# Value products ahead of the turn and of the newest scores, at the end of a group of heads in an attention pipeline

**Profile.** How to read it: one execution, slowest core, us unless ns; L and a number is a source line. 1 busy time by engine, 2 the same in 40 slices (tenths; PEclk the granted TensorE clock), 3 DMA queues, 4 the chain that set the end, 5 groups by cost and what they waited for, 6 DMA issues and landing times. The chain is left out here.

```text
span 2544.5 us, 39823 instructions
## 1 busy us (share of the span) xinstructions
PE 2298.4 (90%) x12759; PEld 1605.6 (63%) x12760; DVE 1861.3 (73%) x3380; ACT 1399.9 (55%) x1766; POOL 351.9 (14%) x254
## 2 busy tenths in 40 slices
PE   7997888888888957999999999999999999999993
PEld 5666555455555844677666667677667666667662
DVE  4342666677876666789887878899889887778883
ACT  4231444465654123576666656677667665556662
POOL 1110000000002211112112112121212112111211
PEclk9997999899998977999999999999999999999996
DMA  4001000000003524798878778889888877877974
GB/s 145 16 17 40 6 5 5 17 1 1 1 1 110 210 90 154 278 345 328 305 279 301 274 280 306 315 302 368 295 320 332 321 283 247 294 268 285 336 285 161
DMA packets 109750, 504.27 MB, mean 198 GB/s; under 512 B 12035, under 2 KB 21438, under 8 KB 75902
## 3 DMA queue, kind: packets, MB, share of 16 engines
q1 hardware_dynamic: 91358, 451.26, 46.1%
q0 software_dynamic: 16032, 43.92, 7.3%
q10 hardware_dynamic: 2304, 8.39, 0.8%
HBM read 467.22 MB, written 36.31 MB: 198 GB/s over the span
## 5 line engine op out<-in xcount | busy, mean ns | idle before, releaser
L1996 DVE TENSOR_TENSOR e_lo<-raw,e_hi 128x2048 fp32r<-128x2048 f32 x396 | 903.4, 2288 | 225.5 <-ACT e_hi L1917 224.3
L1917 ACT CAST e_hi<-raw 128x2048 fp32r<-128x2048 f32 x396 | 754.1, 1908 | 296.2 <-PE e_pU L1793 134.0
L1786 PE MATMUL e_pU<-e_hi,e_xhi 128*128 128x512 f32 x1056 | 313.3, 419 | 3.9 <-ACT e_hi L1917 3.8
L1786 PE MATMUL e_pU<-e_hi,e_xlo 128*128 128x512 f32 x1056 | 287.5, 394 | 0.0
L1793 PE MATMUL e_pU<-e_lo,e_xhi 128*128 128x512 f32 x1056 | 284.5, 391 | 0.0
L1786 PEld LDWEIGHTS e_pU<-e_hi,e_xhi 128*128 128x128 f32 x1056 | 186.0, 191 | 116.6 <-issue 65.0
L1786 PEld LDWEIGHTS e_pU<-e_hi,e_xlo 128*128 128x128 f32 x1056 | 201.3, 191 | 45.6
L1793 PEld LDWEIGHTS e_pU<-e_lo,e_xhi 128*128 128x128 f32 x1056 | 199.5, 189 | 43.1
L1729 POOL DMA_INDIRECT acc<-e_y,e_idx x33 | 62.6, 1897 | 916.7 <-ACT e_y L1940 916.7
L1786 PE MATMUL e_pD<-e_hi,e_hhi 128*128 128x512 f32 x528 | 159.4, 424 | 1.5 <-DVE e_hlo L2002 1.5
L1786 PE MATMUL e_pD<-e_hi,e_hlo 128*128 128x512 f32 x528 | 143.4, 393 | 0.0
(11 more groups left out here) (382 smaller groups left out, 3742.5 us busy)
## 6 DMA issues: line engine op xcount, KB each, us to landing
raw<-in_moe_w SPq DMA_DIRECT2D x396, 1024.0 KB, 7.8
x_t<-in_x SPq DMA_DIRECT2D x8, 512.0 KB, 3.4
raw<-in_w_out SPq DMA_DIRECT2D x8, 512.0 KB, 5.7
r_x<-in_x SPq DMA_DIRECT2D x8, 512.0 KB, 4.7
acc<-r_h ACTq DMA_DIRECT2D x8, 512.0 KB, 5.3
hn<-r_hn ACTq DMA_DIRECT2D x8, 512.0 KB, 4.5
f_h<-acc SPq DMA_DIRECT2D x8, 512.0 KB, 8.0
out<-f_o SPq DMA_DIRECT2D x8, 512.0 KB, 4.1
```

Source lines behind the costliest of these rows:

```text
L1786: last = T.matmul(bank(out, b), a[:, k, :], hi[sl][:, c0 + 512 * b:c0 + 512 * b + 512], start=first and a is a_hi and (k, c0) == steps[0], ...
L1917: nc.scalar.copy(hi[sl][:], raw[r][:]).then_inc(hi_ready, 1)
L1996: V.tensor_tensor(lo[sl][:], raw[r][:], hi[sl][:].bitcast(F32), ALU.subtract).then_inc(lo_ready, 1)
```

**Starting point.**

- time, median of 3 runs: 2547.68 us (2545.14 to 2547.79)
- profiled execution: 2546.39 us, its span 2544.5 us
- TensorE matmul busy: 2298.4 us (90%)
- VectorE busy: 1861.3 us (73%)
- ScalarE busy: 1399.9 us (55%)
- latent stage, 262 to 498 us: TensorE 198.11, VectorE 146.43, ScalarE 102.43 us busy
- sparse stage, 498 to 805 us: TensorE 269.91, VectorE 225.92, ScalarE 173.25 us busy

**Reference program.**

```python
# A) latent heads, causal
s = jnp.einsum('bqhd,bkhd->bhqk', qb, k) * scale
p = masked_softmax(s, k_pos[None, :] <= q_pos[:, None])
o = jnp.einsum('bhqk,bkhd->bqhd', p, v)
...
# B) sparse heads: three branches, gated
o_cmp = jnp.einsum('bghsn,bngd->bsghd', p_cmp, vc)      # compressed keys
o_sel = jnp.einsum('bghqk,bgqkd->bqghd', p_sel, vg)     # selected blocks
o_win = jnp.einsum('bghqk,bkgd->bqghd', p_win, vwb)     # window of 512
o = gates[..., 0:1] * o_cmp + gates[..., 1:2] * o_sel + gates[..., 2:3] * o_win
```

**Change tried.** In each step of `tensor`, the loop that calls `values` for a group that has become complete stands ahead of `turn` and `scores`, and not behind them. In all other steps nothing changes. The other engines' programs stay as they are.

```diff
     def tensor(self, pe, it):
         for s in range(self.U + LAG + 1):
+            for g, (n, *_) in enumerate(self.groups):
+                if n == s - LAG - 1:
+                    self.values(pe, it, g)
             if LAG <= s < self.U + LAG:
                 self.turn(pe, it, s - LAG)
             if s < self.U:
                 self.scores(pe, it, s)
-
-            for g, (n, *_) in enumerate(self.groups):
-                if n == s - LAG - 1:
-                    self.values(pe, it, g)
```

**Estimate beforehand.** No engine is full all the time; a chain through TensorE, VectorE and ScalarE breaks at group ends. Over 19 ends, 10 us by VectorE's path and 18 by ScalarE's, taken as 13, gave 2534.5 us, range 2526 to 2543.

**After the run.** New time over old: 0.9948, so faster.

| | before | after |
|---|---|---|
| time, median of 6 runs | 2547.21 us | 2533.05 us (2531.97 to 2537.62) |
| ratio | | 0.9948, 95% interval 0.9932 to 0.9963 |
| span of the profiled execution | 2544.5 us | 2531.4 us |

The change makes the kernel faster by 13.2 us (0.0052 x 2547.21), about half a per cent, interval 9.4 to 17.3 us. No work went away: the page after shows the same 39823 instructions and nearly the same busy times.

The account below looks back on a forecast made before the run.

Parts of the forecast that it names:

- Everything behind the copy waits with it: At a group's end, VectorE and ScalarE may not copy the next turned bank before the value products; everything later waits too.
- The number of ends: ScalarE waited at 15 sparse and 4 latent group ends, 19 in all; the last group of each loop stays unchanged.
- The gain at one end: At the sparse end shown, VectorE's maximum starts 0.55 us earlier and ScalarE is let go 0.9 us earlier.
- VectorE's path: At a group's end, copy and scaling fit beside the scores, so the maximum starts 0.55 us earlier; 10 us over 19.
- Which path sets the size: Over 19 ends, 10 us by VectorE's path or 18 us by ScalarE's; the forecast took 13 us.
- The wait for the last copy: At the end shown, values start at 529.37, 0.4 us after the earlier scores, because the group's last bank is copied then.
- The rival of the prediction: Where only ScalarE has a bank, VectorE's maximum falls behind values; TensorE waits 0.4 us: 19 x 0.5 lost, 2557; slower 0.06.

**Why the prediction was right.**

I forecast 2534.5 us (2526 to 2543); measured were 2533.05 us and 0.9948 of the time before (0.9932 to 0.9963).

**The main cause.** At the end of a group ScalarE and VectorE may not copy the next turned bank until the value products are done. Before, the newest scores stood ahead of the values, so both readers waited for them too; now the scores run beside the copies and the exponential. With that release alone taken back (TensorE in its new order, both engines held until the newest scores are formed) the kernel took 1.0027 of the time before (1.0004 to 1.0050): the whole gain is gone. With the values still first but the turn behind the scores, which delays the same copies, it also took 1.0027 (1.0015 to 1.0039). The two runs take the release back by different edits, and the second adds no wait to any engine. That settles it against the rival that the values, placed ahead of the scores, cover TensorE's own waits for exponentials: they stood ahead of the scores in both runs, and these waits, 17.7 us before and 13.2 us with the change in the sparse stage, were 18.8 and 18.9 us.

**Everything behind the copy waits with it: right.** In the kernel before, at one such end, a maximum ended at 530.69 us and its exponential started at 534.84, behind a copy that was let go at 534.36. The Trainium skill's "PSUM — Partial Sum Buffer", section "Engine vs sequencer instructions", says that the queues of ScalarE and VectorE are strictly first in, first out; the trace agrees, with 4.15 us between the two.

**The number of ends: right.** 19 ends were counted, 4 in the latent stage and 15 in the sparse one, and the last end of each loop left out. The lead over the kernel before (the time at which a unit's scores end there, less the time here; its growth at an end is called the step) grows at these: 11.9 us over the 19, of a span shorter by 13.1 us. About 1 us came in the latent stage away from the ends; why is open; leads between the ends differ by that much in other traces of this study too.

**The gain at one end: right in kind, sized by the wrong end.** The prediction worked out 0.55 us by VectorE's path and 0.9 us by ScalarE's at one end of the sparse stage with 896 new score columns, and took 13 us between the sums of 10 and 18. Measured at that end: ScalarE's copy 0.92 us earlier, VectorE's maximum 0.70, the whole kernel 0.72. The 0.55 was short by 0.15: the scores began 0.52 us after the turn did (528.54 against 528.02) and not after its recorded 0.79, which gave 0.27 back; the values took 3.17 us to the start of the turn and not 3.28, which gave 0.11; the values began 0.15 later than forecast, and the maximum 0.08 later after the scores' start. And the example does not stand for all: where the next unit is short (384 new columns, scores of about 0.7 us in place of 1.1) the step is 0.4 us, in the latent stage 0.83. The mean is 11.9 / 19 = 0.63 us. The prediction gave no reason for a point between its two sums (0.68 us an end), and it had one size for all ends; that the total came within about 1 us is in part luck.

**Which path sets the size: left open, now clear in the sparse stage.** The prediction split the difference between the two paths. At the 8 sparse ends where both engines have a bank, the later of the two counts, to within 0.06 us. The shown end stands for them in the table below. In two runs one engine alone was held back until the newest scores were formed ("held"); in one the turn was put ahead of the values. At the same end, time gained by ScalarE's copy, by VectorE's maximum, and by the kernel:

| kernel | ScalarE's copy | VectorE's maximum | step |
|---|---|---|---|
| changed | 0.92 | 0.70 | 0.72 |
| ScalarE held | -0.04 | 0.73 | -0.06 |
| VectorE held | 0.93 | -0.07 | -0.06 |
| turn, values, scores | 1.39 | 1.06 | 1.06 |

Each engine waits for the other one step later (exponential for maximum, reciprocal for exponential), so freeing only one is worth nothing here. Over the whole kernel, holding ScalarE alone cost the whole gain (1.0019, 1.0007 to 1.0032); holding VectorE alone left 0.9993 (0.9980 to 1.0006).

In the latent stage this rule fails, though both engines have a bank there too. An end in the kernel before, and the same end with VectorE held (1.54 us ahead of the kernel before here):

```profile
353.09 0.58 ACT L941 COPY m_probsT<-m_pT 128x512 f32<-128x512 f32 x1 [4.24 <-PE m_pO L907]
...
353.83 1.08 DVE L1000 TENSOR_REDUCE m_negmax<-m_pS 128x1 f32<-128x896 f32 x1
```
```profile
350.24 0.59 ACT L942 COPY m_probsT<-m_pT 128x512 f32<-128x512 f32 x1 [2.93 <-PE m_pT L889]
...
352.65 1.08 DVE L1001 TENSOR_REDUCE m_negmax<-m_pS 128x1 f32<-128x896 f32 x1
```

ScalarE's copy comes 1.31 us earlier and VectorE's maximum 0.36 later, and yet the kernel gains 0.39. With the change itself they come 1.31 and 0.43 earlier, and the step is 0.83, more than the later of the two. Holding ScalarE loses 0.30 there. So ScalarE's release is needed in both stages, and VectorE's adds about half of the latent gain; what sets the size in the latent stage stays open.

**The wait for the last copy: right, and it costs.** The prediction let the values start 0.4 us late for the last copy; the trace has 0.40 at that end and 6.8 us over 12 ends of the sparse stage. With the order turn, values, scores, the same work stands ahead of the release, the copy is covered (ScalarE's copy comes 1.39 us earlier than before and not 0.92), and the 19 steps sum to 15.7 us in place of 11.9. The whole time was 0.9933 (0.9913 to 0.9953), whose interval overlaps that of the change; only the traces tell them apart.

**The rival of the prediction: the maximum moved, the loss did not come.** It was feared that VectorE's newest maximum, which before ran during the values wherever only ScalarE had a bank, would come behind them and cost 0.5 us an end. It did come behind them: VectorE stood 5.07 us before it at one such end of the kernel after.

```profile
573.10 0.56 DVE L999 TENSOR_REDUCE n_negmax<-n_pS 128x1 f32<-128x384 f32 x1 [5.07 <-PE n_pS L871]
```

It cost nothing: in the kernel before the next thing that VectorE needed was the exponential behind ScalarE's copy, and it stood 5.38 us for that at the same end.

```profile
580.00 0.16 DVE L1008 RECIPROCAL n_weight<-n_sums 128x1 f32<-128x1 f32 x1 [5.38 <-ACT n_probs L969]
```

The lead still grew, from 6.13 us to between 6.44 and 6.69 after this end, and by 0.39 as a rule at its kind. The same idle time was only moved. The rival's full price, 0.5 us at each of 19 ends, supposed that the earlier release gave nothing. The kernel with both engines held is that case, and by the steps it lost 3.9 us over the 19 ends, 0.2 an end.

**What to carry to other kernels.**

When an engine does a long block that others wait for, put ahead of it only what those others need at once, and behind it what they don't: here the turned bank belongs ahead of the value products and the newest scores behind. When two engines are let go together and feed each other in the next step, do not add up their gains or credit them to one: at the sparse ends the one that got going last set the gain and freeing one alone bought nothing, while at the latent ends freeing ScalarE alone bought 0.39 of 0.83 us. To price such a reordering, take the difference of two traces at one instruction per unit of work: it shows steps of 0.4 us that whole times with a spread of several us can't.

**What the runs showed of the hardware.**

Two blocks of TensorE overlap more than their recorded durations say: transposes recorded as 0.77 us from 528.02 were followed by matmuls of the next block at 528.54, and the turn itself began at 528.02 while the values' records end at 527.03 + 1.06 = 528.09. Times of values, turn and scores taken one after the other from the trace before (3.28 + 0.79 + 1.10 = 5.17 us) came out 0.34 us longer than the same three blocks took in the trace after (524.85 to 529.68, 4.83 us). Of this, 0.27 is that the scores began before the turn's recorded end, and 0.11 that the 3.28 had run on to the readers' start; the scores themselves took 0.04 longer. The recorded ends of matmuls are modelled, so how much of the overlap is real is not shown.
